# Two of six counted score tiles summed on ScalarE as signs, and convolution taps ahead of the row maxima

## The chip, the cores and the metric

One NeuronCore of a Trainium2 chip runs the whole kernel. Its engines work side by side and meet only at semaphores: TensorE (PE, matrix products into PSUM), VectorE (DVE), ScalarE (ACT), GpSimd (POOL) and SyncE (SP, which starts transfers). The metric is the device time of one execution in microseconds (us); lower is better. The kernel before takes 2543.93 us (median of 3 runs, 2541.55 to 2545.06).

## The reference, cut to what matters

One encoder layer for 1024 tokens of width 1024. Normalised tokens go through one input projection. Its columns feed a gated causal convolution of 31 taps over 512 channels (group A) and a sparse attention of 8 heads (group B), in which each query sees the 256 best keys by an index score. Both go through an output projection, and a mixture of 32 experts follows.

```
u = glu_val * sigmoid(glu_gate)
u = causal_depthwise_conv(u, conv_w, conv_b)          # 31 taps
u = silu(layernorm(u))
s_h = relu(einsum('bqhd,bsd->bqhs', qi, ki))
s_idx = where(chunk_k <= chunk_q, einsum('bqhs,bqh->bqs', s_h, wi), -inf)
_, sel = top_k(s_idx, 256)                            # ties: lower key first
p = softmax(q @ k[sel] / 8);  a = p @ v[sel]
h = h + concat([u, a]) @ w_out
h = h + top-4-of-32 MoE(rmsnorm(h));  y = rmsnorm(h)
```

The inputs are drawn at random, positions run from 0 to 1023, and a chunk is 64 positions, so the query tiles of 128 tokens see 128, 256, ..., 1024 keys.

## The kernel before, in words

One program per engine, the order written out by hand, with a semaphore for each hand-over. Everything lies in one SBUF arena. A flag tells at run time whether the chunks run in order (`causal`); engines branch on it (`either`), and the causal branch is the one that runs here.

After the input is normalised and turned, PE makes the index products (L1460), ACT applies the relu to them (L1312) and DVE sums them into `score[:, t, :]`, one row of keys per query of tile t (L1738).

**The search.** For each query DVE looks for the 256th largest score, bit by bit: 32 rounds, each with a trial bound per query. `tally` (L1752) counts, for the six tiles t = 2..7 with more than 256 keys (384 to 1024 wide), how many scores reach the bound: a tensor_scalar with an accumulated sum per tile. Then three small operations on 128x8 numbers (L1766, L1767, L1769) keep or drop the bit and set the next bound. `link` waits for each instruction's own semaphore, so the next one sees its result. After the search, eight operations per tile (L1801 to L1809) turn scores and bounds into the masks `maskq`, the lower keys first among equals.

**Beside the search.** PE sums the gate and value projections in eight groups (L1477; two groups in PSUM, so group i waits for the copies of group i - 2). ACT copies each group, a Sigmoid of the gate (L1337) and a Copy of the value (L1338); POOL multiplies them (L1620). Once channel block 0 is there, ACT makes its 31 tap products (`products`, L1323 and L1328, three buffers) and POOL adds them (L1613); `PRODUCTS_AFTER` says how many products follow each group's copies. Then PE projects V, K and Q, eight tiles each (L1421), ACT copies them (L1272), POOL rotates K and Q (`rotate`, L278 to L283), PE turns them (L1429), ACT copies them back (L1276). One product follows each V tile's copy until the products are done.

**The taps on DVE.** Channel blocks 1 to 3 need 93 steps on DVE (`conv_steps`, L1781 for tap 0, L1785 for the rest), which begin once POOL has added block 0's last product. `CONV_AHEAD[causal]` says where they go: so many ahead of the row maxima, so many after each of bands 0 to 3, so many after bands 4 and 5; what is left is done in band 5.

**Attention.** PE makes the logits of each query tile (L1505) and turns the masks (L1514); DVE takes the row maxima (L1819). Then eight bands (head pair by half of the queries): PE makes masked logits (L1536, L1537, L1543), ACT their exponentials (L1381), PE the weighted sums (L1553), and DVE divides two sums per band (L1857, L1858). In band 6 PE takes the mean of the convolution over the channels (L1566), for which all taps and the divisions of bands 0 to 5 must be done. The output projection (L782) and the experts (L852, L860) follow.

Of the kernel before, what the change touches and what calls it, by code (L numbers as in the profile page):

```python
# [32 lines left out]
TOPK = 256  # L33
# [17 lines left out]

CAP = 192
GMAX = CAP // 32
CONV_AHEAD = {False: (0, 16, 16), True: (28, 4, 13)}
BANDS = 2 * PAIRS
PRODUCTS_AFTER = [0, 0, 4, 4, 4, 4, 4, 4]

WIDTHS = [192, 184, 176, 168, 168, 160, 160, 160, 152, 152, 152, 144, 144] + [136] * 5 + [128] * 14
PLACES = [p for n in range(NE // 2) for p in (NE // 2 - 1 - n, NE // 2 + n)]
# [22 lines left out]
def build(nc, x, positions, norm_mix_g, w_in, idx_k_norm_g, idx_k_norm_b, conv_w, conv_b,  # L82
# [3 lines left out]
    with ctx:  # L86
# [27 lines left out]
        QT, KT, VV, MT, CB, SM = 98304, 114688, 131072, 155648, 172032, 193152  # L114
# [4 lines left out]
        score = at(SC, [NT, SEQ])  # L119
# [10 lines left out]
        cslot = [at(CB + 4 * SLOT * i, [SLOT]) for i in range(5)]  # L130
# [19 lines left out]
        ranks = at(o, [SEQ], F16)  # L150
# [4 lines left out]
        def col(n, dt=F32, rows=(0, P)):  # L155
            nonlocal o
            v = at(o, [n] if isinstance(n, int) else n, dt, rows)
            o += 4 * int(np.prod(n))
            return v

        gmixT, ssq, rms, rstd = col(KD), col(NT), col(NT), col(NT)
        wis = col([NT, HEADS])
        bound, bound_try = col(NT, I32), col(NT, I32)
        count, keep = col(NT), col(NT, I32)
# [8 lines left out]
        selg = at(QT + 4096, [SEQ], BF16)  # L173
        sele = at(QT + 6144, [SEQ], BF16)
        unused = [at(SC + 4096 * t + 2048, [SEQ], BF16) for t in range(NT)]
        conv_acc = [cslot[0][:, PAD:PAD + SEQ], at(QT, [SEQ]), at(QT + 8192, [SEQ]), at(QT + 12288, [SEQ])]
        conv_prod = conv_acc[1:]
        headrow = at(SM + 4096, [HEADS, P], BF16)
        negmax = at(SM + 6144, [NT, HEADS])
        nm_rest = at(SM + 6400, [NT, HEADS])  # L180
# [21 lines left out]
        s_convp = sem("conv_parameters_loaded")  # L202
# [27 lines left out]
        s_tally = sem("scores_tallied")  # L230
        s_mask = sem("mask_ready")
        s_nmz = sem("negmax_rows_zeroed")
        s_la = sem("logits_a")
# [9 lines left out]
        s_cpr = sem("first_channels_product")  # L243
# [57 lines left out]
        def either(eng, causal, body):  # L301

            with eng.If(causal == 0):
                body(False)
            eng.nop()
            with eng.If(causal == 1):
                body(True)
            eng.nop()

        def keys_of(t, causal):  # L310

            return P * (t + 1) if causal else SEQ

        def key_parts(t, causal):

# [935 lines left out]
        def _(act):  # L1251
# [50 lines left out]
            act.wait_ge(s_causal, 1)  # L1302
            causal_flag = act.value_load(causal_i[0:1, 0:1], min_val=0, max_val=1)

            def relus(causal):
# [9 lines left out]
            either(act, causal_flag, relus)  # L1315

            def products():
                act.wait_ge(s_padz, 1 + CC)
                act.wait_ge(s_convp, 16 * N_CONV)
                act.wait_ge(s_acc, NT * HEADS)  # L1320
                act.wait_ge(s_u, 2)
                w = convw[:, 0, :]
                nc.scalar.activation(conv_acc[0], cslot[1][:, 0:SEQ], ACT.Identity, scale=w[:, 0:1], bias=convb[:, 0:1]  # L1323
                                     ).then_inc(s_cpr, 1)
                for k in range(1, TAPS):
                    if k >= 4:
                        act.wait_ge(s_pconv, k - 3)
                    nc.scalar.activation(conv_prod[k % 3], cslot[1][:, k:k + SEQ], ACT.Copy, scale=w[:, k:k + 1]  # L1328
                                         ).then_inc(s_cpr, 1)
                    yield  # L1330

            first_channels = products()
            for i in range(2 * CC):
# [5 lines left out]
                for _ in range(PRODUCTS_AFTER[i]):  # L1339
                    next(first_channels, None)  # L1340
            act.wait_ge(s_u, 2 * CC)
            act.wait_ge(s_padz, 1 + CC)
            for i in range(3 * NT + 2):
# [295 lines left out]
        def _(dve):  # L1639
            steps = [0]  # L1640
            V = nc.vector

            def link(ins):
                steps[0] += 1
                ins.then_inc(s_dve, 1)
                dve.wait_ge(s_dve, steps[0])
# [78 lines left out]
            def middle(causal):  # L1725
# [17 lines left out]

                tallies = [0]

                def tally(bits, op):
                    for t in ranked_tiles:
# [4 lines left out]
                        V.tensor_scalar((ranks.bitcast(BF16), selg)[t % 2][:, 0:w], score[:, t, 0:w], bits[:, t:t + 1], None, op, ALU.add,  # L1752
                                        accum_out=count[:, t:t + 1]).then_inc(s_tally, 1)
                    dve.wait_ge(s_tally, tallies[0])


                ranked_tiles = [t for t in range(NT) if keys_of(t, causal) > TOPK]
                link(V.memset(count, 0.0))
                link(V.memset(bound, 0))
                tally(bound.bitcast(F32), ALU.is_ge)  # L1760
                link(V.tensor_scalar(keep, count, TOPK - 0.5, -1.0, ALU.is_lt, ALU.mult))
                link(V.tensor_copy(bound, keep))
                link(V.tensor_scalar(bound_try, bound, 1 << 30, None, ALU.bitwise_xor))
                for b in range(30, -1, -1):
                    tally(bound_try.bitcast(F32), ALU.is_ge)
                    link(V.tensor_scalar(keep, count, TOPK - 0.5, float(1 << b), ALU.is_ge, ALU.mult))  # L1766
                    link(V.tensor_tensor(bound, bound, keep, ALU.bitwise_xor))  # L1767
                    if b:
                        link(V.tensor_scalar(bound_try, bound, 1 << (b - 1), None, ALU.bitwise_xor))  # L1769
                boundf = bound.bitcast(F32)  # L1770
                dve.wait_ge(s_u, 2 * CC)

                def conv_steps():
                    done = 0
                    for k in range(TAPS):
                        for c in range(1, CC):
                            src, dst, w = cslot[c + 1], conv_acc[c], convw[:, c, :]
                            if done == 0:
                                dve.wait_ge(s_pconv, TAPS - 1)
                            if k == 0:  # L1780
                                V.tensor_scalar(dst, src[:, 0:SEQ], w[:, 0:1], convb[:, c:c + 1], ALU.mult, ALU.add  # L1781
                                                ).then_inc(s_conv, 1)
                            else:
# [142 lines left out]
```

## Time and profile before

| what | before |
|---|---|
| median of 3 runs | 2543.93 us (2541.55 to 2545.06) |
| the profiled execution | 2541.24 us |
| its span, first to last instruction | 2539.4 us |
| mean granted TensorE clock | 0.955 |
| PE busy | 2340.6 us (92%) |
| DVE busy | 1302.6 us (51%) |
| ACT busy | 437.4 us (17%) |
| POOL busy | 612.5 us (24%) |
| chain that ended last, by engine | PE 74%, DVE 22%, issue 2% |
| of it the counts, L1752 | 7% |
| of it the taps, L1785 | 4% |
| L1752, 192 counts | 169.0 us, 943 ns each |
| L1785, 90 taps | 118.1 us, 1385 ns each |

The span begins with the first instruction and ends with the last; the profiled execution's own time is a little longer. Busy time is the sum of an engine's instructions. The chain is followed back from the last instruction, at each step to what released it; its shares say which engine's work the end waited for. A row of a timeline is: start, length, engine, line, operation, output and input with their shape, count; in brackets the idle time of the engine before it, and whose work ended it.

### The profile page before, as it was taken

Reading aid. Unit: us, or ns where it says so; the run is one execution under the profiler, and the core shown is the slowest. Engines: PE = TensorE matmul, PEld = TensorE weight load, DVE = VectorE, ACT = ScalarE, POOL = GpSimd, SP = SyncE. Lnnn points to the kernel's source line nnn. Section 1 sums busy time; section 2 is a strip of 40 time slices with the busy share of each in tenths; the row PEclk is TensorE's granted clock in tenths of the full one; section 3 lists DMA queues with packets and bytes.
Section 4 is the critical chain, followed back from the end, with each engine's and each line's share of the span. In section 5 each row is a group of like instructions: output and inputs, shape, how many; then the busy total and the mean of one; then the engine's idle time right before and its main releaser. Section 6 shows DMA issues by size and latency. Waiting matters only on the chain.

```text
span 2539.4 us, 38055 instructions
## 1 busy us (share of the span) xinstructions
PE 2340.6 (92%) x15348; PEld 1936.6 (76%) x15358; DVE 1302.6 (51%) x2932; ACT 437.4 (17%) x952; POOL 612.5 (24%) x567
## 2 busy tenths in 40 slices
PE   7899999689389969999999999999999999999990
PEld 5434444344135569999999999999999999999990
DVE  5499999879753344434333333333333334343335
ACT  4252311112031101111111111111111111111111
POOL 0004537200000022332322322322222332242310
PEclk9899999799699969999999999999999999999995
DMA  6000100010004189989899898888788788787823
GB/s 174 34 34 0 67 1 1 5 67 1 0 19 135 74 310 323 326 310 323 299 321 323 283 313 317 281 305 311 271 304 310 274 307 290 257 315 248 292 88 141
DMA packets 226471, 511.26 MB, mean 201 GB/s; under 512 B 33296, under 2 KB 33680, under 8 KB 226256
## 3 DMA queue, kind: packets, MB, share of 16 engines
q1 hardware_dynamic: 204544, 449.31, 51.1%
q0 software_dynamic: 21744, 59.40, 6.5%
q8 instruction: 127, 2.08, 0.3%
q14 instruction: 56, 0.46, 0.1%
HBM read 474.72 MB, written 33.95 MB: 200 GB/s over the span
## 4 chain that ended last, share of the span: by engine, by line
PE 74%; DVE 22%; issue 2%; ACT 0%; DMA 0%; SPq 0%; DVEq 0%; ACTq 0%
PE ps L852 40%; PE ps L860 20%; DVE arena L1752 7%; DVE arena L1785 4%; PE ps L782 4%; PE ps L1421 3%; DVE arena L1857 2%; DVE arena L1738 2%; PE ps L1505 2%; PE ps L1553 1%; PE ps L820 1%; PE ps L1566 1%; DVE arena L1769 1%; PE ps L767 1%; DVE arena L1180 0%
## 5 line engine op out<-in xcount | busy, mean ns | idle before, releaser
L852 PE MATMUL ps<-arena 128*128 128x128 f32 (+8 forms) x8192 | 1031.9, 288 | 7.0 <-issue 7.0
L852 PEld LDWEIGHTS ps<-arena 128*128 128x128 f32 x8192 | 1015.4, 191 | 11.9 <-issue 7.1
L860 PE MATMUL ps<-arena 128*128 128x128 f32 (+8 forms) x4096 | 508.9, 286 | 0.0
L860 PEld LDWEIGHTS ps<-arena 128*128 128x128 f32 x4096 | 505.9, 191 | 0.0
L1086 DVE TENSOR_SCALAR arena<-ps,arena 128x128 f32<-128x128 f32 (+8 forms) x256 | 93.8, 366 | 575.2 <-PE ps L852 575.2
L629 POOL DMA_INDIRECT h_scratch<-arena x151 | 162.2, 1074 | 851.6 <-DVE arena L1077 815.4
L611 POOL DMA_INDIRECT arena<-xn_scratch,arena x151 | 144.1, 954 | 524.2 <-DVE arena L927 448.2
L700 ACT ACTIVATE arena<-arena 128x128 f32<-128x128 f32 (+8 forms) x256 | 82.6, 323 | 964.0 <-DVE arena L1086 964.0
L1421 PE MATMUL ps<-arena 128*128 128x512 f32 (+1 forms) x640 | 237.6, 529 | 1.2 <-ACT arena L1338 1.2
L1070 DVE STREAM_TRANSPOSE arena<-arena 128x320 f32<-128x320 f32 (+2 forms) x128 | 62.4, 489 | 332.5 <-ACT arena L709 332.0
L1421 PEld LDWEIGHTS ps<-arena 128*128 128x128 f32 x640 | 109.9, 190 | 114.4 <-issue 112.4
L621 POOL DMA_INDIRECT arena<-h_scratch,arena x151 | 145.5, 964 | 194.8 <-DMA h_scratch<-arena 158.2
L1752 DVE TENSOR_SCALAR_CACHE_REDUCE arena<-arena 128x384 bf16<-128x384 f32 (+2 forms) x192 | 169.0, 943 | 1.1
L709 ACT ACTIVATE arena<-ps,arena 128x128 f32<-128x128 f32 (+8 forms) x256 | 93.9, 380 | 398.8 <-PE ps L860 398.8
L1785 DVE SCALAR_TENSOR_TENSOR arena<-arena 128x1024 f32<-128x1024 f32 x90 | 118.1, 1385 | 0.2
L782 PE MATMUL ps<-arena 128*128 128x512 f32 x256 | 114.5, 606 | 4.0 <-DVE arena L1876 4.0
L1477 PE MATMUL ps<-arena 128*128 128x512 f32 x256 | 112.7, 603 | 3.7 <-ACT arena L1312 3.7
L1477 PEld LDWEIGHTS ps<-arena 128*128 128x128 f32 x256 | 49.5, 194 | 66.8 <-issue 66.8
L782 PEld LDWEIGHTS ps<-arena 128*128 128x128 f32 x256 | 49.1, 195 | 63.9 <-issue 59.1
L1092 DVE TENSOR_TENSOR arena<-arena 128x128 f32<-128x128 f32 (+8 forms) x256 | 78.9, 308 | 29.6 <-ACT arena L700 0.5
L1059 DVE STREAM_TRANSPOSE arena<-arena 128x256 f32<-128x256 f32 x151 | 82.8, 609 | 19.1 <-DMA arena<-xn_scratch,arena 18.9
L1088 DVE TENSOR_SCALAR arena<-ps,arena 128x128 f32<-128x128 f32 (+8 forms) x256 | 91.4, 357 | 0.0
(265 smaller groups left out, 1700.8 us busy)
## 6 DMA issues: line engine op xcount, KB each, us to landing
arena<-in_w_gate_up SPq DMA_DIRECT2D x128, 2048.0 KB, 14.3
arena<-in_w_down SPq DMA_DIRECT2D x32, 4096.0 KB, 15.6
arena<-in_w_in SPq DMA_DIRECT2D x6, 2048.0 KB, 8.2
arena<-in_x SPq DMA_DIRECT2D x16, 512.0 KB, 6.8
xn_scratch<-arena SPq DMA_DIRECT2D x9, 512.0 KB, 2.6
h_scratch<-arena SPq DMA_DIRECT2D x9, 512.0 KB, 3.6
arena<-in_w_out SPq DMA_DIRECT2D x1, 4096.0 KB, 14.0
arena<-h_scratch SPq DMA_DIRECT2D x8, 512.0 KB, 7.1
```

Source lines behind the costliest of these rows:

```text
L611: nc.gpsimd.indirect_dma_start(xg[:, i, :], None, x_quarters, bass.IndirectOffsetOnAxis(slot_idx[it.slot][:, i:i + 1], 0)).then_inc(s_gat, 16)
L621: nc.gpsimd.indirect_dma_start(h_rows[:, i, :], None, h_quarters, bass.IndirectOffsetOnAxis(slot_idx[it.slot][:, i:i + 1], 0)).then_inc(s_ ...
L629: nc.gpsimd.indirect_dma_start(h_quarters, bass.IndirectOffsetOnAxis(slot_idx[it.slot][:, i:i + 1], 0), h_rows[:, i, :], None).then_inc(s_ ...
L709: nc.scalar.activation(yT[:, f % 4, 0:it.width], ps[:, 3 + f % 4, 0:it.width], ACT.Identity, bias=biasdT[:, f, place]).then_inc(s_yT, 1)
L782: last = nc.tensor.matmul(wo_banks(t)[:, n, :], mix(k, t), wout[:, k, 512 * n:512 * n + 512], start=(k == CC), stop=(k == CC - 1))
L852: last = nc.tensor.matmul(ps[:, j % 3, a * CAP:a * CAP + w], w_gu[j // 4][:, k, a, c:c + P], xgT[:, k, 0:w], start=(k == 0), stop=(k == KD ...
L860: return nc.tensor.matmul(ps[:, 3 + f % 4, 0:w], w_dn[it.down][:, k, P * f:P * f + P], hT[:, k, 0:w], start=(k == 0), stop=(k == FJ - 1))
L1086: V.tensor_scalar(gmin[:, 0:w], ps[:, j % 3, 0:w], biasT[:, j, place], LIMIT, ALU.add, ALU.min).then_inc(s_glm, 1)
L1421: last = nc.tensor.matmul(ps[:, u % 2, 0:n], hnT[:, k, t * P:t * P + P], w[:, k, 0:n], start=(k == 0), stop=(k == KD - 1))
L1477: last = nc.tensor.matmul(ps[:, bank, :], w[:, k, m * P:m * P + P], hnT[:, k, 512 * n:512 * n + 512], start=(k == 0), stop=(k == KD - 1))
L1752: V.tensor_scalar((ranks.bitcast(BF16), selg)[t % 2][:, 0:w], score[:, t, 0:w], bits[:, t:t + 1], None, op, ALU.add, accum_out=count[:, t: ...
L1785: V.scalar_tensor_tensor(dst, src[:, k:k + SEQ], w[:, k:k + 1], dst, ALU.mult, ALU.add).then_inc(s_conv, 1)
```

## The change

In each of the 32 rounds, the two widest tiles of the causal branch (t = 6 and 7, 896 and 1024 keys) are no longer counted by DVE. ACT sums the signs of (bound - score) over their columns, with an accumulator, into the same `count` (`sum_signs`). DVE counts the other four tiles, now those below the bound. One operation compares the counts with `need`, set once; two more update the bound in place. `s_try` tells ACT that a bound is there, `s_signs` tells DVE that two sums are. A sum of signs differs from a count where a score equals the bound, so the two tiles get one exact step after the rounds: 15 small operations and one count each by DVE at the next bound.

ACT's eight gate copies and the tap products of channel block 0 now stand inside the rounds: copies ahead of the signs of rounds 5, 9, 12, 16, 19, 23, 27 and 30, one product after the signs of each round from 10 on (22), the last eight after the V tiles' copies. POOL's order follows. DVE's taps of blocks 1 to 3 go 60 ahead of the row maxima (28 before), 4 after each of bands 0 to 3 as before, 9 after band 4 (13 before) and the rest, 8, after band 5 (36 before).

```diff
-CONV_AHEAD = {False: (0, 16, 16), True: (28, 4, 13)}
+CONV_AHEAD = {False: (0, 16, 16), True: (60, 4, 9)}
-PRODUCTS_AFTER = [0, 0, 4, 4, 4, 4, 4, 4]
+GLU_AFTER_TALLY = [5, 9, 12, 16, 19, 23, 27, 30]
+FIRST_PRODUCT_TALLY = 10
+PRODUCTS_AFTER = [sum(n >= FIRST_PRODUCT_TALLY for n in range(lo, hi))
+                  for lo, hi in zip(GLU_AFTER_TALLY, GLU_AFTER_TALLY[1:] + [32])]
...
+        tally_junk = [at(KT + 4096 * b, [SEQ], BF16) for b in range(2)]
...
+            def sum_signs(n, causal):
+                act.wait_ge(s_try, n + 1)
+                for a, t in enumerate(tallied_by_act(causal)):
+                    w, done = keys_of(t, causal), n * len(tallied_by_act(causal)) + a
+                    if done >= 2:
+                        act.wait_ge(s_signs, done - 1)
+                    nc.scalar.activation(tally_junk[done % 2][:, 0:w], score[:, t, 0:w], ACT.Sign, scale=-1.0,
+                                         bias=bound.bitcast(F32)[:, t:t + 1], accum_out=count[:, t:t + 1]).then_inc(s_signs, 1)
...
+            def index_and_gates(causal):
+                relus(causal)
+                channels = products()
+                for n in range(32):
+                    for i in range(2 * CC):
+                        if GLU_AFTER_TALLY[i] == n:
+                            copy_glu(i)
+                    sum_signs(n, causal)
+                    if n >= FIRST_PRODUCT_TALLY:
+                        next(channels)
+                act.wait_ge(s_signs, 32 * len(tallied_by_act(causal)))
...
-                tally(bound.bitcast(F32), ALU.is_ge)
-                link(V.tensor_scalar(keep, count, TOPK - 0.5, -1.0, ALU.is_lt, ALU.mult))
-                link(V.tensor_copy(bound, keep))
-                link(V.tensor_scalar(bound_try, bound, 1 << 30, None, ALU.bitwise_xor))
-                for b in range(30, -1, -1):
-                    tally(bound_try.bitcast(F32), ALU.is_ge)
-                    link(V.tensor_scalar(keep, count, TOPK - 0.5, float(1 << b), ALU.is_ge, ALU.mult))
-                    link(V.tensor_tensor(bound, bound, keep, ALU.bitwise_xor))
-                    if b:
-                        link(V.tensor_scalar(bound_try, bound, 1 << (b - 1), None, ALU.bitwise_xor))
+                for t in ranked_tiles:
+                    w = keys_of(t, causal)
+                    link(V.memset(need[:, t:t + 1], w - 2 * TOPK + 1.5 if t in signed_tiles else w - TOPK + 0.5))
...
+                V.memset(bound, 0).then_inc(s_try, 1)
+                for n in range(32):
+                    bit = 31 - n
+                    dve.wait_ge(s_try, n + 1)
+                    tally([t for t in ranked_tiles if t not in signed_tiles])
+                    dve.wait_ge(s_signs, (n + 1) * len(signed_tiles))
+                    link(V.tensor_tensor(over, count, need, ALU.is_gt))
+                    if n == 0:
+                        link(V.tensor_scalar(bound, over, -1.0, None, ALU.mult))
+                    else:
+                        link(V.scalar_tensor_tensor(bound, over, bit, bound, ALU.logical_shift_left, ALU.bitwise_xor))
+                    if bit:
+                        V.tensor_scalar(bound, bound, 1 << (bit - 1), None, ALU.bitwise_xor).then_inc(s_try, 1)
...
+                tally(signed_tiles, over)
+                for t in signed_tiles:
+                    link(V.tensor_scalar(low[:, t:t + 1], count[:, t:t + 1], keys_of(t, causal) - TOPK + 0.5, -1.0, ALU.is_lt, ALU.mult))
...
-                dve.wait_ge(s_u, 2 * CC)
...
                             if done == 0:
+                                dve.wait_ge(s_u, 2 * CC)
                                 dve.wait_ge(s_pconv, TAPS - 1)
```

## Rows read from the trace of the kernel before

**Rows 1.** Timeline of PE; start, length (us), engine, line, operation, count, idle before.
```profile
168.62 112.68 PE L1477 MATMUL ps<-arena 128*128 128x512 f32 x256 [3.67 <-ACT arena L1312]
282.47 75.80 PE L1421 MATMUL ps<-arena 128*128 128x512 f32 x176 [1.18 <-ACT arena L1338]
...
466.80 1.19 PE L1505 MATMUL ps<-arena 64*128 64x128 f32 x6 [3.16 <-issue]
476.97 2.19 PE L1505 MATMUL ps<-arena 64*128 64x128 f32 x10 [8.98 <-DVE arena L1819]
...
630.59 1.57 PE L1553 MATMUL ps<-arena 128*128 128x256 f32 x8
...
676.68 9.94 PE L1566 MATMUL ps<-arena 128*128 128x512 f32 x16 [40.88 <-DVE arena L1858]
```

**Rows 2.** Timeline of DVE, the first round of the search, and its end.
```profile
170.43 0.61 DVE L1752 TENSOR_SCALAR_CACHE_REDUCE arena<-arena 128x384 bf16<-128x384 f32 x1
...
173.37 0.08 DVE L1752 DVE_READ_ACCUMULATOR arena<-arena 128x1 f32 x1
...
175.63 0.08 DVE L1752 DVE_READ_ACCUMULATOR arena<-arena 128x1 f32 x1
...
176.37 0.61 DVE L1752 TENSOR_SCALAR_CACHE_REDUCE arena<-arena 128x384 bf16<-128x384 f32 x1
...
378.15 0.23 DVE L1797 TENSOR_SCALAR arena<-arena 128x128 bf16<-128x128 f32 x1
```

**Rows 3.** The chain of waits in order of time; start, length (us), what.
```profile
433.02 3.90 DVE arena L1781 x3
...
601.53 15.63 DVE arena L1785 x13
...
625.30 43.14 DVE arena L1785 x36
```

**Rows 4.** Timeline of POOL: the first and the last rotation.
```profile
345.25 0.73 POOL L278 TENSOR_TENSOR arena<-arena 128x256 f32<-128x256 f32 x1 [17.56 <-ACT arena L1272]
...
348.21 1.27 POOL L283 TENSOR_TENSOR arena<-arena 128x512 f32<-128x512 f32 x1
...
454.87 1.53 POOL L278 TENSOR_TENSOR arena<-arena 128x256 f32<-128x256 f32 x1
...
460.34 2.12 POOL L283 TENSOR_TENSOR arena<-arena 128x512 f32<-128x512 f32 x1
```

**Rows 5.** Groups of ACT's instructions by line; busy us, mean ns, idle before.
```profile
L1328 ACT ACTIVATE arena<-arena 128x1024 f32<-128x1024 f32 x30 | 33.1, 1146 | 1.2 <-POOL arena L1613 1.2
...
L1257 ACT ACTIVATE arena<-arena 128x1024 f32<-128x1024 f32 x8 | 8.4, 1054 | 4.4 <-DMA arena<-in_x 3.9
...
L1257 ACT ACTIVATION_READ_ACCUMULATOR arena<-arena 128x1 f32 x8 | 1.5, 186 | 0.0
...
L1337 ACT ACT_TABLE_LOAD x1 | 1.3, 1283 | 0.0
```

**Rows 6.** Timeline of ACT: the last gate copy, the last V copy, the first K copy.
```profile
281.33 0.60 ACT L1337 ACTIVATE arena<-ps 128x512 f32<-128x512 f32 x1 [8.16 <-PE ps L1477]
...
337.70 0.60 ACT L1272 ACTIVATE arena<-ps 128x512 f32<-128x512 f32 x1 [6.27 <-PE ps L1421]
344.57 0.60 ACT L1272 ACTIVATE arena<-ps 128x512 f32<-128x512 f32 x1 [6.27 <-PE ps L1421]
```

**Rows 7.** Timeline of DVE and POOL: one round beside POOL's adds.
```profile
231.46 1.50 DVE L1766 TENSOR_SCALAR arena<-arena 128x8 int32<-128x8 f32 x1
...
233.19 1.90 DVE L1769 TENSOR_SCALAR arena<-arena 128x8 int32<-128x8 int32 x1
...
228.80 8.41 POOL L1613 TENSOR_TENSOR arena<-arena 128x1024 f32<-128x1024 f32 x4
```

**Rows 8.** Busy time by stretch: length, busy by engine, granted clock, DMA share, GB/s.
```profile
168.60:173.80 5.20, 5.18 (x6) 2.18 (x7) 4.92 (x13) 1.17 (x1) 0.00 (x0) 0.50 0.69 261
```

**Rows 9.** Busy time of the taps, L1785, in the stretch shared with POOL's rotations.
```profile
436.90:462.40 25.50, 25.50 (x14) 0.90 0.00 0
```

More of the change, by code:

```diff
@@ L162, in build @@
         wis = col([NT, HEADS])
-        bound, bound_try = col(NT, I32), col(NT, I32)
-        count, keep = col(NT), col(NT, I32)
+        bound = col(NT, I32)
+        count, need, over = col(NT), col(NT), col(NT, I32)
+        sign, low, carry_bit = col(NT, I32), col(NT, I32), col(NT, I32)
         chunk_q = col(NT)
@@ L230, in build @@
         s_tally = sem("scores_tallied")
+        s_try = sem("bound_to_try_ready")
+        s_signs = sem("score_signs_summed")
         s_mask = sem("mask_ready")
@@ L312, in keys_of, with ranked, tallied_by_act @@
             return P * (t + 1) if causal else SEQ
+        def ranked(causal):
+            return [t for t in range(NT) if keys_of(t, causal) > TOPK]
+        def tallied_by_act(causal):
+            return ranked(causal)[-2:] if causal else ranked(causal)[-3:]
         def key_parts(t, causal):
@@ L1303, in _, with products @@
             causal_flag = act.value_load(causal_i[0:1, 0:1], min_val=0, max_val=1)
+            def products(already=0):
+                w = convw[:, 0, :]
+                if not already:
+                    act.wait_ge(s_padz, 1 + CC)
+                    act.wait_ge(s_convp, 16 * N_CONV)
+                    act.wait_ge(s_acc, NT * HEADS)
+                    act.wait_ge(s_u, 2)
+                    nc.scalar.activation(conv_acc[0], cslot[1][:, 0:SEQ], ACT.Identity, scale=w[:, 0:1], bias=convb[:, 0:1]
+                                         ).then_inc(s_cpr, 1)
+                for k in range(1 + already, TAPS):
+                    if k >= 4:
+                        act.wait_ge(s_pconv, k - 3)
+                    nc.scalar.activation(conv_prod[k % 3], cslot[1][:, k:k + SEQ], ACT.Copy, scale=w[:, k:k + 1]
+                                         ).then_inc(s_cpr, 1)
+                    yield
             def relus(causal):
@@ L1313, in relus, with copy_glu @@
                                          ).then_inc(s_relu, 1)
[L1315 to L1333, printed above, removed]
+            def sum_signs(n, causal):
[6 more added lines that the diff above has]
+                                         bias=bound.bitcast(F32)[:, t:t + 1], accum_out=count[:, t:t + 1]).then_inc(s_signs, 1)
+            def copy_glu(i):
                 act.wait_ge(s_glu, i + 1)
@@ L1338, in _ @@
                 nc.scalar.activation(rot[i % 2], ps[:, i % 2, :], ACT.Copy).then_inc(s_gluc, 1)
-                for _ in range(PRODUCTS_AFTER[i]):
-                    next(first_channels, None)
+            first_products = sum(PRODUCTS_AFTER)
+            def index_and_gates(causal):
[9 more added lines that the diff above has]
+                act.wait_ge(s_signs, 32 * len(tallied_by_act(causal)))
+            either(act, causal_flag, index_and_gates)
+            first_channels = products(first_products)
             act.wait_ge(s_u, 2 * CC)
@@ L1744, in middle, with tally @@
                 tallies = [0]
-                def tally(bits, op):
-                    for t in ranked_tiles:
+                def tally(tiles, at_bits=bound):
+                    bits = at_bits.bitcast(F32)
+                    for t in tiles:
                         w = keys_of(t, causal)
@@ L1751, in tally @@
                             dve.wait_ge(s_tally, tallies[0] - 2)
-                        V.tensor_scalar((ranks.bitcast(BF16), selg)[t % 2][:, 0:w], score[:, t, 0:w], bits[:, t:t + 1], None, op, ALU.add,
+                        V.tensor_scalar((ranks.bitcast(BF16), selg)[t % 2][:, 0:w], score[:, t, 0:w], bits[:, t:t + 1], None, ALU.is_lt, ALU.add,
                                         accum_out=count[:, t:t + 1]).then_inc(s_tally, 1)
                     dve.wait_ge(s_tally, tallies[0])
-                ranked_tiles = [t for t in range(NT) if keys_of(t, causal) > TOPK]
+                ranked_tiles, signed_tiles = ranked(causal), tallied_by_act(causal)
@@ L1758, in middle @@
                 link(V.memset(count, 0.0))
-                link(V.memset(bound, 0))
-                tally(bound.bitcast(F32), ALU.is_ge)
-                link(V.tensor_scalar(keep, count, TOPK - 0.5, -1.0, ALU.is_lt, ALU.mult))
-                link(V.tensor_copy(bound, keep))
-                link(V.tensor_scalar(bound_try, bound, 1 << 30, None, ALU.bitwise_xor))
-                for b in range(30, -1, -1):
-                    tally(bound_try.bitcast(F32), ALU.is_ge)
-                    link(V.tensor_scalar(keep, count, TOPK - 0.5, float(1 << b), ALU.is_ge, ALU.mult))
-                    link(V.tensor_tensor(bound, bound, keep, ALU.bitwise_xor))
-                    if b:
-                        link(V.tensor_scalar(bound_try, bound, 1 << (b - 1), None, ALU.bitwise_xor))
+                for t in ranked_tiles:
+                    w = keys_of(t, causal)
+                    link(V.memset(need[:, t:t + 1], w - 2 * TOPK + 1.5 if t in signed_tiles else w - TOPK + 0.5))
@@ new lines, in middle @@
+                for t in range(NT):
+                    if t not in ranked_tiles:
+                        link(V.memset(need[:, t:t + 1], 0.0))
+                V.memset(bound, 0).then_inc(s_try, 1)
[11 more added lines that the diff above has]
+                        V.tensor_scalar(bound, bound, 1 << (bit - 1), None, ALU.bitwise_xor).then_inc(s_try, 1)
@@ new lines, in middle @@
+                a0, a1 = signed_tiles[0], signed_tiles[-1] + 1
+                above, up, neg, lo = over[:, a0:a1], carry_bit[:, a0:a1], sign[:, a0:a1], low[:, a0:a1]
+                link(V.tensor_scalar(neg, bound[:, a0:a1], 31, None, ALU.arith_shift_right))
+                link(V.tensor_tensor(above, bound[:, a0:a1], neg, ALU.bitwise_xor))
+                link(V.tensor_scalar(lo, above, 0xFFFF, None, ALU.bitwise_and))
+                link(V.tensor_tensor(above, above, lo, ALU.bitwise_xor))
@@ new lines, in middle @@
+                link(V.tensor_scalar(lo, lo, 1.0, None, ALU.add))
+                link(V.tensor_scalar(up, lo, 0x10000, None, ALU.bitwise_and))
+                link(V.tensor_tensor(lo, lo, up, ALU.bitwise_xor))
+                link(V.tensor_tensor(above, above, up, ALU.add))
+                link(V.tensor_tensor(above, above, lo, ALU.bitwise_or))
+                link(V.tensor_tensor(above, above, neg, ALU.bitwise_xor))
+                tally(signed_tiles, over)
+                for t in signed_tiles:
+                    link(V.tensor_scalar(low[:, t:t + 1], count[:, t:t + 1], keys_of(t, causal) - TOPK + 0.5, -1.0, ALU.is_lt, ALU.mult))
@@ L1770, in middle @@
+                link(V.tensor_tensor(above, above, bound[:, a0:a1], ALU.bitwise_xor))
+                link(V.tensor_tensor(above, above, lo, ALU.bitwise_and))
+                link(V.tensor_tensor(bound[:, a0:a1], bound[:, a0:a1], above, ALU.bitwise_xor))
                 boundf = bound.bitcast(F32)
-                dve.wait_ge(s_u, 2 * CC)
                 def conv_steps():
```

## The prediction

> **What bounds the kernel now.** I read the chain of waits first, in order of time, then the timelines of TensorE (PE), VectorE (DVE), ScalarE (ACT) and GpSimd (POOL) over the stretch the change touches, 168 to 680 us; behind it the expert blocks keep PE busy to the end, so a shift at 680 us is a shift of the span. Three stretches matter.
>
> From 168.6 to 453 us PE runs without a gap: 112.7 us of gate products, then 24 projection tiles for V, K and Q [rows 1]. Beside it DVE does the 32 rounds of the search to 378.15 [rows 2], the masks to 433.02 and 28 taps [rows 3]. So the stretch has two chains of like length: PE's ends through POOL's rotations of K and Q (last one done 460.34 + 2.12 = 462.46 [rows 4]) and reaches the logits at 466.80; DVE's ends with the taps, and the next row of logits waits 8.98 us for it, to 476.97 [rows 1]. DVE is last by about 10 us, so time taken off the search is worth at most those 10 us there, however much it is.
>
> The row maxima follow, then eight bands. Bands 4 and 5 hold 13 and 36 taps, 15.63 and 43.14 us [rows 3], 1.20 us each, and PE stands idle 40.88 us ahead of the convolution's mean at 676.68 [rows 1]. That idle time is what the change can really win: the search only makes the room to which those taps go.
>
> **A round of the search.** Before: 176.37 - 170.43 = 5.94 us [rows 2]. DVE keeps four counts, to the accumulator read at 173.37: 2.94 us. Of what follows the last count (175.63 to 176.37, 0.74 us) three small operations remain, as before. 2.94 + 0.74 = 3.68 us. ACT does the columns of the other two. No row shows Sign. Nearest is Square with an accumulator, 1.054 us for 1024 columns plus a read of 0.186; a pointer operand adds 0.09 (the products, 1.146) [rows 5]. So 1.15 + 0.19 and, with 128 columns less, 1.04 + 0.19: 2.57 us, from 2.38 (no pointer cost) up to 5.1 (a table load of 1.283 per Sign, a rival below). I take 2.45 with the overlap of neighbours, plus 0.15 to wake (an estimate): done at 2.6, under DVE's 3.06. From round 10 on a product follows, 1.15 us: ACT is busy 3.7 us of 3.68, just full. A gate copy needs 1.14 us more (281.33 to PE's 282.47 [rows 1, 6]). In round 9 it fits the idle time; in round 5 it comes with the one table load (+0.75); in rounds 12, 16, 19, 23 and 27 signs end at 1.14 + 3.7 + 2.45 = 7.3 against DVE's 6.7 of the second round, +0.55 each; round 10 has two products, +0.6.
>
> The start moves to 171.5 (eight more memsets, 0.13 each). In the code the eighth copy (copy 7) stands ahead of round 30: 171.5 + 30 x 3.68 + 0.75 + 0.6 + 5 x 0.55 = 286.0, copies done 287.2. No copy comes too early or starves PE: PE needs 112.7/8 = 14 us per gate group and is double buffered, copies come every 3.5 rounds, 13 to 14 us.
>
> The new waits: behind DVE's wait for the signs stand only its own small operations; behind ACT's wait for the next bound stand the products and gate copies, for which POOL and PE wait, and that is the price just counted. No DMA is moved: the loads of the K and Q weights still wait for PE's last gate sum, which keeps its time, and POOL's multiplications of the gates follow the copies by a few us, with nothing behind them but adds.
>
> **POOL's adds.** DVE's small operations stop while POOL adds: undisturbed, three of them take 176.37 - 175.71 = 0.66 us [rows 2]; beside the adds of 228.80 two of them took 1.50 and 1.90, 3.0 us lost in one round [rows 7], while the counts kept their length. 22 adds now fall one in each round. In the forecast a product ends 3.75 us after its round began, the add (about 2.1 us, 8.41/4) fills the first 2.1 us of the next round, and the small operations come at 3.06: no collision. Ends: 0 and 3.0 us a round; I take 0, since the gap is 0.95 us.
>
> **PE chain.** The V projection starts at 287.3 and not 282.47, after 6 us without work. After a gap of 3.67 us PE ran 5.2 us at a granted 0.50, the 1.2 GHz level [rows 1, 8], which costs 2.6 us (nothing, if the clock holds). V's end, 344.57 - 6.87 - 0.3 = 337.4 before [rows 6], becomes 344.9, a shift of 7.5; POOL's first rotation 345.25 [rows 4] becomes 352.7.
>
> **DVE and POOL up to the row maxima.** The search ends near 294, the exact step (15 small operations at 0.2, two counts, 2.4 together) adds 5.5: masks from 299.5. They took 54.9 us against rotations and here meet only POOL's last eight adds, so they end by 354. The first tap waits for the 30th product's add: V tile 7 copied at 337.70 + 7.5 = 345.2 [rows 6], product 1.15, add 2.1: 349. So 60 taps begin between 349 and 354, however short the masks are. The first three take 3.9 [rows 3]; the other 57 meet the rotations: 14 taps began in 25.5 us [rows 9], about 1.95 us each counted to their ends, 111 us: DVE is done at 464 to 469. POOL, one operation per tap, needs 7.59 us for a contested rotation and 4.23 for a free one [rows 4]: 57/4 = 14.25 of the 16 contested, 352.7 + 110 + 1.75 x 4.23 = 470.1. Logits begin 466.80 - 462.46 = 4.34 later, 474.4. So POOL, not DVE, ends last here. PE then needs the 1.2 us of its first six products, which stood ready before: 16 products end near 477.8 where they ended at 479.16. This stretch gives **1.3 us**. The row maxima cost the same; PE is again at the low clock.
>
> **Bands.** The taps are 60 + 16 + 9 + 8 = 93 where they were 28 + 16 + 13 + 36. In the times of before: band 4 starts at 601.53, 9 x 1.20 to 612.4, its two reciprocals and products 676.68 - 625.30 - 43.14 = 8.2 to 620.6, 8 x 1.20 to 630.2; PE's last product of band 5 ends 630.59 + 1.57 = 632.2 [rows 1], and 8.2 later, at 640.4, the mean begins instead of 676.68. So **36.3 us** and not the 32 taps' 38.4, as PE's sums now come last. Up to 2.3 us more if PE's idle time of 4 to 5 us leaves the clock high (the mean's 16 products took 9.94); I take none.
>
> **Sum.** 1.3 + 36.3 = 37.6 us off the profiled execution's 2541.24: 2503.6. The median lies 2.7 above that execution: **2506**.
>
> **Rivals.**
> ACT is the bound. It is full in product rounds; half a microsecond more a round (slower Sign, longer wake) moves copy 7, and with it V, K, Q and the logits, by 30 x 0.5 = 15 us: 2521. For it: 3.70 of 3.68. Against: every duration is bounded by rows of the same engine.
>
> Sign and Sigmoid need different tables. The trace loads one at the gates (1.283 us), and Copy and Identity run behind it without another [rows 5]. If each gate copy cost two loads, copies 5 and 30 lose 1.28 each, 9 loses 1.95, five others 2.57: 17.4 us, 2523. The Trainium skill, "ScalarE: Activation LUTs", "Table sets: the hidden batching unit", says to group calls by set, and its "What ACT_TABLE_LOAD costs" puts a switch at about 2.66 us with the drain. By that figure 16 switches would cost 42.6 where rows give 20.5, and the time would be about 2542. The row reads 1.283 and has no drain beside it.
>
> POOL's adds hit the small operations: the slower side. Place: DVE, rounds 10 to 29, when the add of one round begins about 1 us later than I put it. Price up to 3.0 x 20 = 60 us on copy 7, and one for one on the logits: 2566. It decides from 38/20 = 1.9 us a round; below that it only eats gain. For it: it happened before. Against: adds then came in fours over 8.4 us, now one of 2.1.
>
> The taps' room is false: the moved taps end last on DVE. With masks at 54.9 DVE ends at 469, 5 us before POOL's chain; even 10 us more gives 2511. It lies within the forecast.
>
> More than forecast: the clock stays high at V, in the row maxima and at the mean, 2.6 + about 4 + 2.3: 2497 or below.
>
> **How the numbers follow.** Forecast 2497 to 2514: 0.64. More gain: 0.08. ACT-bound or tables, 2514 to 2530: 0.19. POOL partly, 2530 to 2539: 0.03. No change, within 0.2% (5 us, about what a measurement of this kernel can tell): 0.03. Slower: 0.03. Range 2495 to 2526 leaves about 0.18 out. Faster 0.94, same 0.03, slower 0.03.
>
> **What would show it.** Sign of 1.04 and 1.15 us with reads of 0.19 and no table loads between; rounds of about 3.7 us, five or six of 4.2; copy 7 near 286 and PE idle 6 us behind it, then granted 0.50; small operations of 0.17 in nearly all rounds; POOL's last rotation near 470 with DVE idle some 8 us ahead of the first row maximum at 475; 8 taps in band 5; the mean near 639, PE idle under 6 us. I am wrong if small operations stretch to 1 to 2 us in most rounds, if copy 7 comes after 295, or if PE still waits over 10 us ahead of the mean.

## The result, and the profile after

The changed kernel takes **2529.26 us** (median of 5 runs, 2528.18 to 2530.36), beside 2543.15 us for the kernel before (5 runs, 2541.55 to 2545.06): a ratio of 0.9945, 95% interval 0.9931 to 0.9960. It is faster, by 13.9 us and not by the 37.6 forecast, and lies 3 us above the upper end of the range. The profiled execution took 2528.2 us, its span 2526.4 us, at a mean granted clock of 0.959.

First the page of the profile after: busy time of each engine, and the shares of the chain that ended last.

```profile
PE 2343.7 (93%) x15358; PEld 1935.9 (77%) x15358; DVE 1282.6 (51%) x2831; ACT 509.1 (20%) x1081; POOL 641.4 (25%) x567
...
PE 73%; DVE 5%; issue 1%; ACT 0%; SPq 0%; DMA 0%; DVEq 0%; ACTq 0%
```

DVE's share of the chain fell from 22% to 5%. Yet DVE's busy time fell by only 20 us, although 64 counts of the two widest tiles left the rounds and its counts as a whole fell from 169.0 us to 98.8. Two things took up much of that room. One is the taps: 90 of them took 149.7 us where they took 118.1, as most of the 57 ahead of the row maxima now run beside POOL's rotations. The other stands in the groups of DVE's instructions in the stretch of the search (busy us, mean ns of one, idle time before them):

```profile
L1817 DVE TENSOR_SCALAR arena<-arena 128x8 int32<-128x8 int32 x31 | 36.5, 1177 | 1.1
L1792 DVE TENSOR_SCALAR_CACHE_REDUCE arena<-arena 128x768 bf16<-128x768 f32 x32 | 32.2, 1008 | 0.0
...
L1811 DVE TENSOR_TENSOR arena<-arena 128x8 int32<-128x8 f32 x32 | 5.3, 167 | 1.8 <-ACT arena L1353 0.7
L1815 DVE SCALAR_TENSOR_TENSOR arena<-arena 128x8 int32<-128x8 int32 x31 | 5.2, 167 | 1.1
```

Three small operations of like shape close a round. Two take 0.167 us each; the third, L1817, which writes the next bound and releases ACT and DVE into the next round, takes 1.177 in the mean, more than a count of 768 columns. Taken singly, in the timelines of DVE, ACT and POOL over the rounds in which it changes:

```profile
224.24 0.17 DVE L1817 TENSOR_SCALAR arena<-arena 128x8 int32<-128x8 int32 x1
224.44 0.61 DVE L1792 TENSOR_SCALAR_CACHE_REDUCE arena<-arena 128x384 bf16<-128x384 f32 x1
...
227.50 0.17 DVE L1811 TENSOR_TENSOR arena<-arena 128x8 int32<-128x8 f32 x1
227.70 0.17 DVE L1815 SCALAR_TENSOR_TENSOR arena<-arena 128x8 int32<-128x8 int32 x1
227.90 1.95 DVE L1817 TENSOR_SCALAR arena<-arena 128x8 int32<-128x8 int32 x1
...
233.35 1.95 DVE L1817 TENSOR_SCALAR arena<-arena 128x8 int32<-128x8 int32 x1
...
224.44 1.04 ACT L1353 ACTIVATE arena<-arena 128x896 bf16<-128x896 f32 x1
...
225.48 1.13 ACT L1353 ACTIVATE arena<-arena 128x1024 bf16<-128x1024 f32 x1
226.52 0.19 ACT L1353 ACTIVATION_READ_ACCUMULATOR arena<-arena 128x1 f32 x1
226.62 1.14 ACT L1332 ACTIVATE arena<-arena 128x1024 f32<-128x1024 f32 x1
229.89 1.04 ACT L1353 ACTIVATE arena<-arena 128x896 bf16<-128x896 f32 x1 [2.14 <-DVE arena L1817]
...
224.38 1.99 POOL L1652 TENSOR_TENSOR arena<-arena 128x1024 f32<-128x1024 f32 x1 [1.20 <-ACT arena L1332]
227.83 2.00 POOL L1652 TENSOR_TENSOR arena<-arena 128x1024 f32<-128x1024 f32 x1 [1.46 <-ACT arena L1332]
```

The round that begins at 224.44: ACT's signs are done at 226.71, its product at 227.76, POOL's add starts at 227.83, and DVE's third operation at 227.90, 0.07 us too late. It ends at 229.85, as the add does (229.83). One round earlier the add came at 224.38, after the third operation had begun, and nobody waited. From 227.90 on every round is alike: ACT sets out when the held operation ends, its product ends 3.3 us later, the add begins again just ahead of the next third operation, and a round takes 233.35 - 227.90 = 5.45 us instead of 3.66. The last held L1817 is at 314.95, that is (314.95 - 227.90)/5.44 = 16 rounds on, 17 of them; with one hit of 1.14 us earlier (at 204.48, beside POOL's multiplication of a gate, 204.32 to 205.58) the excess is 17 x 1.78 + 0.97 = 31.2 us, which is 36.5 - 31 x 0.17.

What that does to PE, and the rows that answer to [rows 1], [rows 4] and [rows 6]:

```profile
309.26 0.57 ACT L1361 ACTIVATE arena<-ps 128x512 f32<-128x512 f32 x1
...
310.37 77.59 PE L1460 MATMUL ps<-arena 128*128 128x512 f32 x176 [22.39 <-ACT arena L1362]
...
374.94 1.56 POOL L285 TENSOR_TENSOR arena<-arena 128x256 f32<-128x256 f32 x1 [3.83 <-ACT arena L1287]
...
497.09 1.12 PE L1468 MATMUL ps<-arena 128*128 128x128 f32 x4 [6.61 <-POOL arena L290]
501.00 3.34 PE L1544 MATMUL ps<-arena 64*128 64x128 f32 x16 [2.79 <-issue]
...
501.80 0.29 DVE L1886 CUSTOM_DVE_ANT_0 arena<-ps,arena 128x128 bf16<-128x128 f32 x1 [5.88 <-PE ps L1544]
...
664.79 8.80 PE L1605 MATMUL ps<-arena 128*128 128x512 f32 x16 [4.51 <-DVE arena L1925]
```

In the kernel before, the first row maximum, in DVE's timeline, is this:

```profile
476.63 0.28 DVE L1819 CUSTOM_DVE_ANT_0 arena<-ps,arena 128x128 bf16<-128x128 f32 x1
```

The last gate copy comes at 309.3 (forecast 286.0), PE waits 22.39 us for it, V starts at 310.4 instead of 282.47, the rotations start at 374.9 instead of 345.25, and the row maxima at 501.8 instead of 476.6: **25.2 us lost**. From the row maxima to the convolution's mean it is 664.79 - 501.80 = 163.0 us instead of 676.68 - 476.63 = 200.05: **37.1 us won**. That is 11.9 of the 13 us by which the span is shorter; the mean's 16 products took 8.80 instead of 9.94, which is the rest.

### The profile page after: what moved, and what is told of

It reads as the page before. It is cut to its first block, busy times and chain, and to the rows that moved or that the text cites. A ratio compares the mean times of both kernels' runs of the same rounds, so it can differ in the third digit from the quotient of the medians.

```text
span 2526.4 us, 38157 instructions
## 1 busy us (share of the span) xinstructions
PE 2343.7 (93%) x15358; PEld 1935.9 (77%) x15358; DVE 1282.6 (51%) x2831; ACT 509.1 (20%) x1081; POOL 641.4 (25%) x567
## 4 chain that ended last, share of the span: by engine, by line
PE 73%; DVE 5%; issue 1%; ACT 0%; SPq 0%; DMA 0%; DVEq 0%; ACTq 0%
PE ps L867 40%; PE ps L875 20%; PE ps L797 4%; PE ps L1592 2%; PE ps L1544 2%; DVE arena L1924 2%; PE ps L835 1%; PE ps L1582 1%; PE ps L1605 1%; PE ps L782 1%; DVE arena L1195 0%; PE ps L1575 0%; PE ps L1576 0%; DVE arena L1852 0%; DVE arena L1925 0%
## 5 line engine op out<-in xcount | busy, mean ns | idle before, releaser
L1852 DVE SCALAR_TENSOR_TENSOR arena<-arena 128x1024 f32<-128x1024 f32 x90 | 149.7, 1736 | 0.2
L1792 DVE TENSOR_SCALAR_CACHE_REDUCE arena<-arena 128x384 bf16<-128x384 f32 (+4 forms) x130 | 98.8, 816 | 1.2
## 6 DMA issues: line engine op xcount, KB each, us to landing
arena<-in_w_out SPq DMA_DIRECT2D x1, 4096.0 KB, 13.9
```

## The experiments

Theory A: the loss is POOL's add, which starts just ahead of the round's third small operation and holds it; PE's chain and all behind it carry the delay. Theory B, the rival: ACT has become the bound of the rounds. The kernel before, run beside the experiments on the same chips, took 2543.31 us both times (13 runs, then 9).

**1. The add waits for the next bound.** POOL's add k now also waits until DVE has written the bound of the next round, so it can't start ahead of the third operation.

```diff
                     pool.wait_ge(s_cpr, k + 1)
+                    if k <= sum(PRODUCTS_AFTER):
+                        pool.wait_ge(s_try, min(32, FIRST_PRODUCT_TALLY + k + 1))
```

> The changed kernel, in which POOL holds each add of rounds 10 to 31 until the next round's bound is out (one more wait, no work removed). Theory A (the add begins 3.4 us into its round, just ahead of DVE's third small operation, and holds it 1.95 us instead of 0.17; PE's V projection then starts one for one later): the third operation is back at 0.17, rounds take 3.7 us (4.2 with a gate copy), the last gate copy comes near 287 instead of 309, V starts near 288 instead of 310, and the time falls by about 22 us to 2507 (2500 to 2513). Theory B (ACT is the bound: signs, product and copies fill the round of 5.44 us): a wait more can't help, rounds stay at 5.4 us and the time at 2529 or above.

Measured: 2498.38 us (2497.24 to 2501.93), ratio 0.9829 (0.9813 to 0.9845). Group, timelines of DVE, POOL, PE and ACT:

```profile
L1819 DVE TENSOR_SCALAR arena<-arena 128x8 int32<-128x8 int32 x31 | 6.3, 203 | 1.1
...
227.99 0.17 DVE L1819 TENSOR_SCALAR arena<-arena 128x8 int32<-128x8 int32 x1
228.20 0.61 DVE L1794 TENSOR_SCALAR_CACHE_REDUCE arena<-arena 128x384 bf16<-128x384 f32 x1
...
228.29 2.00 POOL L1654 TENSOR_TENSOR arena<-arena 128x1024 f32<-128x1024 f32 x1 [1.67 <-DVE arena L1819]
...
284.37 75.80 PE L1460 MATMUL ps<-arena 128*128 128x512 f32 x176 [2.80 <-ACT arena L1362]
...
635.57 8.51 PE L1605 MATMUL ps<-arena 128*128 128x512 f32 x16 [4.50 <-DVE arena L1927]
...
283.26 0.57 ACT L1361 ACTIVATE arena<-ps 128x512 f32<-128x512 f32 x1
...
471.45 0.29 DVE L1888 CUSTOM_DVE_ANT_0 arena<-ps,arena 128x128 bf16<-128x128 f32 x1 [10.57 <-PE ps L1544]
```

One wait more, and the kernel is 31 us faster. The add starts 0.46 us later than the one of 227.83, just behind the third operation, which is back at 0.17 (the mean of 0.203 holds one hit of 1.14 by a gate's multiplication, as before); ACT's work is the same, and the rounds take 3.67. Theory B falls. The time is 1.6 us below the range that A gave: PE's idle time ahead of V is 2.80 us, and the clock stays at 1.00 behind it.

**2. The search's change alone**: the taps back where they were.

```diff
-CONV_AHEAD = {False: (0, 16, 16), True: (60, 4, 9)}
+CONV_AHEAD = {False: (0, 16, 16), True: (28, 4, 13)}
```

> The changed kernel with the taps of DVE where they were (28 ahead of the row maxima, 13 after band 4, 36 after band 5), so the search change alone. Theory A (the chain over the gate copies, PE's projections and POOL's rotations ends last ahead of the row maxima, DVE waits): the row maxima start 10 to 25 us later than the 476.6 of before, some of it less than in the changed kernel because fewer taps meet the rotations, the bands take what they took, and the kernel is slower than before: 2553 to 2566. Rival (DVE's chain is last there): with 32 taps fewer the row maxima start well before 476, and the time is at or below the 2543 of before.

Measured: 2558.17 us (2555.63 to 2560.42), ratio 1.0062 (1.0046 to 1.0079): slower than before, as A has it. The row maxima, in DVE's timeline:

```profile
492.96 0.29 DVE L1886 CUSTOM_DVE_ANT_0 arena<-ps,arena 128x128 bf16<-128x128 f32 x1 [58.74 <-PE ps L1544]
```

DVE stands idle 58.74 us there: the search did make the room, and PE's chain still arrives 16.3 us later than before.

**3. The taps alone**: the kernel before with the new places of the taps.

```diff
-CONV_AHEAD = {False: (0, 16, 16), True: (28, 4, 13)}
+CONV_AHEAD = {False: (0, 16, 16), True: (60, 4, 9)}
```

> The kernel before with only the taps moved (60, 4 and 9), the search as it was. Theory A (the search only makes room): DVE is last ahead of the row maxima, 32 taps of 1.20 us behind POOL's last rotation move them by 38 us, the mean comes 36 us earlier after them, the sum is +2: 2543 to 2549. Rival (the moved taps alone bring the gain, the search brings nothing): 2505 to 2530.

Measured: 2542.50 us (2540.97 to 2547.09), ratio 1.0002 (0.9993 to 1.0012): no gain and no loss, half a microsecond below the range that A gave, and far from the rival's 2505 to 2530. PE's timeline:

```profile
516.21 2.19 PE L1505 MATMUL ps<-arena 64*128 64x128 f32 x10 [48.67 <-DVE arena L1819]
```

PE waits 48.67 us for DVE where it waited 8.98 [rows 1]; the 39.2 us by which that row is later are what the bands give back. So the parts alone are worth about 0 and -15 us, and together +14: the taps need the room that only the search makes.

**4. The product ahead of the signs**: ACT makes each round's product first, so the add comes early in the round, beside DVE's counts.

```diff
-                    sum_signs(n, causal)
                     if n >= FIRST_PRODUCT_TALLY:
+                        act.wait_ge(s_try, n + 1)
                         next(channels)
+                    sum_signs(n, causal)
```

> The changed kernel with each round's tap product on ACT ahead of its two signs instead of behind them (rounds 10 to 31). Theory A (where the add falls decides): the add runs from 1.3 to 3.4 us of its round, the signs end at 3.4 and DVE's small operations follow undisturbed, so rounds take 4.1 us instead of 5.44 although the signs now end 1.1 us later; last gate copy near 293, V start near 294, time 2513 (2507 to 2519). Theory B (ACT is the bound): the same work on ACT in another order, 2529 as before or slower.

Measured: 2507.03 us (2506.83 to 2507.80), ratio 0.9859 (0.9842 to 0.9875), at the lower end of A's range. The groups of DVE in the search:

```profile
L1818 DVE TENSOR_SCALAR arena<-arena 128x8 int32<-128x8 int32 x31 | 6.3, 203 | 1.1
...
L1812 DVE TENSOR_TENSOR arena<-arena 128x8 int32<-128x8 f32 x32 | 5.4, 168 | 11.1 <-ACT arena L1353 10.8
```

The third operation is back at 0.203 us here too, with no wait on POOL: what counts is when the add falls, not how it is made to. The price of this order is that DVE now waits for the signs, 10.8 us in all: the time is 9 us above the first experiment's.

**5. The wait for the first ten adds only.** Does the collision need a start, or does it come whenever an add is free?

```diff
-                    if k <= sum(PRODUCTS_AFTER):
+                    if k <= 10:
                         pool.wait_ge(s_try, min(32, FIRST_PRODUCT_TALLY + k + 1))
```

> The wait of e1 is kept for POOL's first ten adds alone (rounds 11 to 20); the other adds are free, as in the changed kernel. Theory A (without the wait the add comes to rest just ahead of the third small operation in any round that has one, whatever happened before): the stretched 1.95 us operations come back within two rounds of the last held add, in some 9 of the rounds 22 to 30 at 1.77 us each, V starts at about 300 us instead of 284.4 (e1) or 310.4 (the changed kernel), with some cold clock after PE's idle time, and the time is 2514 us (2509 to 2519). Theory C (the collision needs the disturbance of the early rounds, and then only keeps itself up): the later rounds stay at 3.67 us, V starts within 2 us of e1's, and the time is 2498 to 2501 us.

Measured: 2517.96 us (2517.72 to 2518.78), ratio 0.9902 (0.9887 to 0.9917), within A's range. POOL's timeline at the last add that had to wait and the first free ones, then DVE's and PE's:

```profile
246.96 2.00 POOL L1654 TENSOR_TENSOR arena<-arena 128x1024 f32<-128x1024 f32 x1 [0.57 <-ACT arena L1332]
250.24 2.00 POOL L1654 TENSOR_TENSOR arena<-arena 128x1024 f32<-128x1024 f32 x1 [1.29 <-ACT arena L1332]
255.69 2.00 POOL L1654 TENSOR_TENSOR arena<-arena 128x1024 f32<-128x1024 f32 x1 [3.44 <-ACT arena L1332]
...
250.32 1.95 DVE L1819 TENSOR_SCALAR arena<-arena 128x8 int32<-128x8 int32 x1
255.76 1.95 DVE L1819 TENSOR_SCALAR arena<-arena 128x8 int32<-128x8 int32 x1
...
304.73 1.94 DVE L1819 TENSOR_SCALAR arena<-arena 128x8 int32<-128x8 int32 x1
...
300.14 77.52 PE L1460 MATMUL ps<-arena 128*128 128x512 f32 x176 [18.67 <-ACT arena L1362]
```

The first free add, at 250.24, is already 0.08 us ahead of the third operation, and all eleven third operations from there to 304.73 take 1.95. Nine of them, up to 293.84, lie ahead of the last gate copy, and V starts at 300.14, 15.8 us (about 9 x 1.78) later than in the first experiment. So the collision needs no start: the order's own timing leads into it, and it comes back at once. The rival that I called theory C falls.

**6 to 8. More from the first experiment.** In it DVE still stands idle 12.89 us ahead of band 0's division, while 57 taps press on POOL's rotations. Two kernels move 8 and 16 taps there:

```diff
-CONV_AHEAD = {False: (0, 16, 16), True: (60, 4, 9)}
+CONV_AHEAD = {False: (0, 16, 16), True: (52, 4, 9)}
...
-                        for _ in range(CONV_AHEAD[causal][1 + n]):
+                        for _ in range(CONV_AHEAD[causal][1 + n] + (8 if causal and band == 0 else 0)):
```

> e1, with eight of the 60 taps ahead of the row maxima moved to the place ahead of attention band 0's head, where VectorE stands idle for 12.89 us in e1. Theory A (the taps beside POOL's rotations hold the logits back): the taps end about 8 x 1.8 = 14 us earlier, two more rotations run at 4.2 instead of 7.7 us, the row maxima start 6 to 7 us earlier (465 instead of 471.5), the eight taps fit into band 0's idle time, and the time is 2492 us (2489 to 2496). Rival: the logits wait for something else on PE, or the eight taps push band 0's head back by as much: 2497 to 2500 us, not told from e1.

> e1, with sixteen taps moved from ahead of the row maxima to ahead of band 0's head. Theory A: the row maxima start 13 us earlier than in e1 (458), the sixteen taps need 16 x 1.15 = 18 us where 12.9 us were idle, so that band 0's head is 5 us late behind them; if all of that counts, 2491 us (2487 to 2497), if PE has other work in between, as little as 2485. Rival (taps don't hold the logits): later than e1 by those 5 us, 2503 us.

A third adds to the first of them an earlier place for two pairs of gate copies:

```diff
-GLU_AFTER_TALLY = [5, 9, 12, 16, 19, 23, 27, 30]
+GLU_AFTER_TALLY = [5, 9, 12, 16, 19, 23, 26, 29]
```

> e5, with the last two pairs of gate copies behind rounds 26 and 29 instead of 27 and 30. Theory A (V waits for the last gate copy, 2.80 us of idle PE in e1): the last copy ends 3.7 us earlier, V follows the gate products without idle time, 2.5 us less than e5: 2489.5 us (2486 to 2493). Rival (what PE gains at V it loses at POOL's rotations or at the row maxima, which do not move): same as e5 within 1 us.

Measured: 8 taps moved, 2495.17 us (2490.81 to 2496.04), ratio 0.9810 (0.9797 to 0.9824); 16 moved, 2500.81 (2500.65 to 2502.08), ratio 0.9835 (0.9821 to 0.9848); 8 moved and earlier copies, 2493.21 (2492.78 to 2495.67), ratio 0.9807 (0.9793 to 0.9820). The row maxima and band 0's division with 8 taps moved, in DVE's timeline:

```profile
465.01 0.29 DVE L1888 CUSTOM_DVE_ANT_0 arena<-ps,arena 128x128 bf16<-128x128 f32 x1 [19.49 <-PE ps L1544]
...
543.05 3.36 DVE L1926 RECIPROCAL arena<-ps 64x512 f32<-64x512 f32 x1 [3.29 <-PE ps L1592]
```

and with 16 moved, the first operation of POOL's last two rotations, then DVE:

```profile
448.41 0.72 POOL L285 TENSOR_TENSOR arena<-arena 128x256 f32<-128x256 f32 x1 [3.10 <-ACT arena L1287]
...
455.72 0.72 POOL L285 TENSOR_TENSOR arena<-arena 128x256 f32<-128x256 f32 x1 [3.09 <-ACT arena L1287]
...
464.76 0.29 DVE L1888 CUSTOM_DVE_ANT_0 arena<-ps,arena 128x128 bf16<-128x128 f32 x1 [35.02 <-PE ps L1544]
...
549.04 3.36 DVE L1926 RECIPROCAL arena<-ps 64x512 f32<-64x512 f32 x1
```

PE's timeline has the mean, first with 8 taps moved, then with 16:

```profile
629.06 8.49 PE L1605 MATMUL ps<-arena 128*128 128x512 f32 x16 [4.51 <-DVE arena L1927]
...
636.98 8.80 PE L1605 MATMUL ps<-arena 128*128 128x512 f32 x16 [4.50 <-DVE arena L1927]
```

Eight taps do what was expected: the row maxima start 6.4 us earlier than in the first experiment (471.45), the taps fit into band 0's idle time, and the mean begins at 629.06 instead of 635.57. The medians are 3.2 us apart and their intervals overlap, so the gain is read from the trace and not from the times. Sixteen taps miss: 2491 us was expected and 2500.81 measured. Of the 13 us that A put at the row maxima 6.7 came, hardly more than with eight taps: a free rotation now waits for ACT's copy of the next tile, and tiles come every 455.72 - 448.41 = 7.31 us. So the taps hold the logits back, but only by what a rotation beside taps takes longer than PE needs for a tile (7.7 against 7.3 us) and by what has piled up until they end. And band 0's division, 6.0 us later than with eight taps, counts in full and more (mean at 636.98, 7.9 later). The earlier copies miss too: they bring V forward to 282.44 but leave the mean at 629.05 and the time within the intervals of the run without them, as the rival had it. POOL's rotations, still beside taps, keep the end where it was.

## Why the prediction was wrong

**The step that failed** is "POOL's adds ... no collision. Ends: 0 and 3.0 us a round; I take 0, since the gap is 0.95 us". The row that showed the mechanism was on the table [rows 7], and so was the rival that came true, at 3 in 100 for a part of it (2530 to 2539) and 3 in 100 for a slower kernel. The measured 2529.26 lies in the stretch that was put to ACT or the tables, by chance and for neither of these causes. Two things in the step were wrong.

One term was too long. The signs were to be done 2.6 us after the round began and the add to start at 3.75 or later; they were done at 226.71 - 224.44 = 2.27 and the add started at 227.83 - 224.44 = 3.39. The instructions themselves were right (1.04, 1.13, reads of 0.19, a product of 1.14, for forecasts of 1.04, 1.15, 0.19, 1.15). What was too much is the 0.15 us to wake (the first sign starts 0.03 behind the third operation's end) and the overlap of neighbours, which a read beside the next instruction made larger.

And the gap was measured on one side only. 0.95 us is the way from the add's end to the next small operations. The other side is the add's start against the third operation of its own round, which the forecast's own numbers put at 3.06 + 0.4 = 3.46: a gap of 3.75 - 3.46 = 0.29 us, smaller than the error of the term. It came out at -0.07. With 0 and 3.0 as the ends, that gap, and not 0.95, should have set the chance.

**The size.** The price was 1.78 us a round and not 3.0, since one of the three operations is held and not two, in 17 rounds. The rival counted 20 rounds on copy 7, the last gate copy, and said that it decides "from 38/20 = 1.9 us a round". Only 15 of the 17 lie ahead of that copy: 15 x 1.78 is 26.7 us, V starts 310.37 - 284.37 = 26.0 us later than in the first experiment, and the kernel stayed 13.9 us faster.

**What stood.** From the row maxima to the mean 37.1 us were won, 36.3 forecast, with 9 and 8 taps behind bands 4 and 5 (10.85 and 9.65 us) and PE's idle time at 4.51. No table load stands between signs and gate copies: one load of 1.283 us in round 5 and one for the V copies at 320.26 (the rival of 2523 falls). DVE waits 0.7 us in all for signs (the ACT rival falls). POOL and not DVE is last ahead of the row maxima. The gap of 22.39 us ahead of V cost clock; the stretch behind it (length, busy time of the engines, granted clock, DMA share, GB/s):

```profile
310.30:316.00 5.70, 5.63 (x9) 2.50 (x10) 5.56 (x12) 3.32 (x6) 3.48 (x3) 0.68 0.00 1
```

A mean of 0.68, between the levels of 1.2 and 2.4 GHz (0.50 and 1.00), costs 5.7 x 0.32 = 1.8 us (an estimate from this row), where 2.6 were put for a gap of 6 us; behind the first experiment's 2.80 us the clock stays at 1.00.

**Smaller misses.** The copies' 0.55 us per round did not show as such: in the first experiment, where rounds are free, the last copy comes at 283.26 and not 286.0, so V starts 2.9 us earlier than forecast, without the cold clock; the row maxima come at 471.45 and the mean at 635.57 (forecast some 475 and 640). That kernel is what the forecast described, and at 2498 it is 8 us below 2506. In the changed kernel the rotations began 22 us later than forecast and took 374.94 to 497.04, 122 us for a forecast of 117. The 14 that met taps, from 388.73 on, took 108.3 us, and the 57 taps 109.7, for forecasts of 110 and 111. The excess is in the first two, 13.8 us where 7.4 were put: the first fell beside DVE's last masks, which now end at 382.3, and POOL then waited 1.3 us for a copy. The forecast's 110 is itself a slip, as 14.25 x 7.59 is 108.2; that alone would have made 2506 about 2504.

The Trainium skill, "SBUF — State Buffer", section "Who interferes with whom", says that VectorE and GpSimd share one pair of ports, that a tensor_scalar can contend for it in a two-port mode, but not in the form that also writes out its accumulator, and that whoever issues first keeps it for the whole instruction. The trace agrees: the counts beside the add of 224.38 keep their 0.61 us, the operation that came 0.07 us late was held to the add's end (229.85 and 229.83). In which mode that operation ran, no row shows.

## What to carry to other kernels

When work of one engine can block another, place both edges of each instruction on the round's time line and compare the smaller gap with the error of the estimate; a gap of 0.3 us built from terms good to 0.4 us is a coin toss and belongs in the range. In a loop of waits the blocked operation sets the start of the blocker's next turn, so one hit can become every hit; a wait that costs nothing (here POOL's add behind the next bound) ties the order down, and was worth 31 us. And change parts that need each other can be worth nothing singly: taps alone 0, search alone -15, both +14, both without the collision +45.

## What the runs showed of the hardware

An operation of 0.17 us, 0.07 us late, was held 1.95 us, to the end of POOL's add, seventeen times in a row. No semaphore ties the two, so the engines do not meet only at semaphores, as the description of the chip at the start has it. It is not a matter of one form: after the search a tensor_tensor on 128x2 numbers (L1827, at 323.37) took 1.90 us beside the add of 323.26, where the one of 325.51 took 0.16.

The loop settled on this state by itself, in the first round in which ACT set out together with DVE and the add was free: the round of 224.44 in the changed kernel, after four adds that hit nothing, and the round that ends with 250.32 in the fifth experiment. Within these few tenths of a microsecond faster signs were the worse ones: had they taken 0.15 us longer, the add would have started behind the third operation, as it did at 224.38. That last sentence follows from the rows but was tried only with the add held (the first experiment) and with the product moved (the fourth), not with slower signs.
